# Down weights in 8 KB runs, chunks issued without a landing wait, closing sums after the last activations

## The edit

The down weights are cut so that partition p of a block of 256 rows holds rows 2p and 2p+1, one run of 8 KB instead of two of 4 KB, and `act_sb` is written with even and odd columns apart to match. The wait for the third chunk back before each issue in the loop is gone. In the last expert the preparation of further experts is left out, on TensorE, VectorE and GpSimd. The additions of all four tiles come after the last expert's activations. Before a result copy and before the closing squares ScalarE runs a one-element instruction of the same function. The hunks that are cut only lower the counts in the code for extra blocks.

```diff
--- before.py
+++ after.py
@@ -274,7 +274,7 @@
         w_in_v = w_in[0].rearrange("(j p) c -> p j c", p=P)
         w_out_v = w_out[0].rearrange("(j p) c -> p j c", p=P)
         w_gu_v = w_gate_up[0].rearrange("e (j p) c -> e p j c", p=P)
-        w_dn_v = w_down[0].rearrange("e (j p) c -> e p j c", p=P)
+        w_dn_v = w_down[0].rearrange("e (j p a) c -> e p j (a c)", p=P, a=2)
 
 
         s_x = [sem(f"x_loaded{i}") for i in range(TT)]
@@ -435,8 +435,8 @@
             def dn_chunk(e, c, signal=None):
                 src = w_dn_v[e] if isinstance(e, int) else \
                     w_dn_v[bass.ds(e, 1)].rearrange("a p j c -> (a p) j c")
-                sp.dma_start(dn_slot[:, 2 * c:2 * c + 2, :],
-                             src[:, 2 * c:2 * c + 2, :]).then_inc(signal or dn_loaded[c], 16)
+                sp.dma_start(dn_slot[:, 2 * c:2 * c + 2, :].rearrange("p a b -> p (a b)"),
+                             src[:, c, :]).then_inc(signal or dn_loaded[c], 16)
 
 
 
@@ -447,8 +447,7 @@
                 slot, e = 1 - s, it * 2 + s
                 q = blocks_before(it * 2 + (s + 1))
 
-                n_gu, n_other, n_dn = it * 16 + 16, it * 16 + (16 + 16 * s), it * 32 + (16 * s + 16)
-                for at, (kind, c) in enumerate(load_order):
+                for kind, c in load_order:
                     if kind == "gu" and c % 2 == 0:
 
                         sp.wait_ge(gu_part[c // 2] if c < KT - 2 else gu_done, q)
@@ -457,13 +456,6 @@
                         sp.wait_ge(y_done if c else y_half, q)
                         sp.sem_inc(slot_free, 1)
 
-                    kind_b, c_b = load_order[at - AHEAD]
-                    if kind_b == "dn":
-                        sp.wait_ge(dn_loaded[c_b], n_dn if at < AHEAD else n_dn + 16)
-                    elif at < AHEAD:
-                        sp.wait_ge(gu_loaded[s][c_b], n_other)
-                    else:
-                        sp.wait_ge(gu_loaded[slot][c_b], n_gu + 16)
                     if kind == "gu":
                         gu_chunk(slot, it * 2 + (s + 2), c)
                     else:
@@ -505,7 +497,6 @@
                 if c == 2:
                     sp.wait_ge(y_done, q)
                     sp.sem_inc(slot_free, 1)
-                sp.wait_ge(dn_loaded[c], (NE - 1) * 16)
                 dn_chunk(NE - 1, c)
             for i in range(TT):
                 sp.dma_start(x2_sb[:, i, :], x2_tiles[i]).then_inc(x2_loaded, 16)
@@ -708,7 +699,8 @@
                     u_next = pool.value_load(counts_i[0:1, bass.ds(e + (U_AT + 1), 1)], min_val=0, max_val=2 * NE)
                     rest = pool.value_load(counts_i[0:1, bass.ds(e + C_AT, 1)], min_val=0, max_val=1)
                     count = pool_count(e)
-                    gather(s, it * 2 + (s + 3), pool_count(e + 2))
+                    if not (last and s):
+                        gather(s, it * 2 + (s + 3), pool_count(e + 2))
                     with pool.If(count > HB):
                         scatter(s, 0, u + 2)
                     with pool.If(count > 3 * HB):
...
@@ -857,9 +849,14 @@
                 act.wait_ge(g_ready, n)
                 nc.scalar.activation(s_t[:, h, :], g_t[:, h, :], ACT.Sigmoid, scale=ALPHA).then_inc(sig_ready, 1)
 
+            def use_table(function, at):
+
+                nc.scalar.activation(sm[:, 196 + at:197 + at], zero_col, function)
+
             def take_y(u, n, n_scattered):
 
                 act.wait_ge(scattered[1 if u else 0], n_scattered * 16 + 16)
+                use_table(ACT.Copy, 1 if u else 0)
                 act.wait_ge(y_done, n)
                 w = SUB if u == 2 else 2 * SUB
                 nc.scalar.activation(y_rows[:, 1 if u else 0, 0:w], ps[:, 5 if u else 4, 0:w],
@@ -905,6 +902,7 @@
                         take_y(0, q_all + (i * NB + 2), a_all + i)
                         take_y(1, q_all + (i * NB + 4), z_all + i)
 
+            use_table(ACT.Square, 2)
             act.wait_ge(all_scattered, 1)
             for i in range(TT):
                 act.wait_ge(moe_sum, i + 1)
@@ -1161,7 +1159,9 @@
                 V.tensor_tensor(s_t[:, h, :], g_t[:, h, :], s_t[:, h, :], ALU.mult).then_inc(glu_ready, 1)
                 dve.wait_ge(gu_evac, n)
                 dve.wait_ge(glu_ready, n)
-                V.scalar_tensor_tensor(act_sb[:, h, :], u1_t[:, h, :], 1.0, s_t[:, h, :],
+                V.scalar_tensor_tensor(act_sb[:, h, :].rearrange("p (a n) -> p a n", a=2),
+                                       u1_t[:, h, :].rearrange("p (n a) -> p a n", a=2), 1.0,
+                                       s_t[:, h, :].rearrange("p (n a) -> p a n", a=2),
                                        ALU.add, ALU.mult).then_inc(act_ready, 1)
 
             def take_act(k, n):
@@ -1305,16 +1305,14 @@
                     count = dve_load(e, S)
                     rest = dve_load(e + C_AT, 1)
 
-                    take_parts(s, it * 2 + (s + 3))
-                    token_ids(s)
-                    hot(it * 2 + (s + 3))
-                    dve.wait_ge(scattered[0], a * 16 + 16)
-                    dve.wait_ge(scattered[1], z * 16 + 16)
-                    take_rows(1 - s, it * 2 + (s + 2))
-                    select_bias(1 - s, it * 2 + (s + 1))
-                    if last and s:
-                        with dve.If(n_extra <= 0):
-                            add_rows((0, 1))
+                    if not (last and s):
+                        take_parts(s, it * 2 + (s + 3))
+                        token_ids(s)
+                        hot(it * 2 + (s + 3))
+                        dve.wait_ge(scattered[0], a * 16 + 16)
+                        dve.wait_ge(scattered[1], z * 16 + 16)
+                        take_rows(1 - s, it * 2 + (s + 2))
+                        select_bias(1 - s, it * 2 + (s + 1))
                     with dve.If(count > HB):
                         clamp(0, q + 1)
                         glu(0, q + 1)
@@ -1328,7 +1326,8 @@
                         clamp(2, q + 3)
                         glu(2, q + 3)
                         clamp(3, q + 4)
-                    take_x(it * 2 + (s + 2))
+                    if not (last and s):
+                        take_x(it * 2 + (s + 2))
                     with dve.If(count > HB):
                         take_act(1, q + 2)
                     with dve.If(count > 3 * HB):
@@ -1337,13 +1336,13 @@
                         take_act(3, q + 4)
                     with dve.If(rest > 0):
                         take_act(2, q_next)
-                assert seq.n - n0 == LOOP_DVE
+                assert seq.n - n0 == (LOOP_DVE // 2 if last else LOOP_DVE)
 
             with dve.Fori(0, NE // 2 - 1) as it:
                 two_experts(it, False)
             with dve.Fori(NE // 2 - 1, NE // 2) as it:
                 two_experts(it, True)
-            seq.n, seq.off = n0 + LOOP_DVE * (NE // 2), None
+            seq.n, seq.off = n0 + LOOP_DVE * (NE // 2) - LOOP_DVE // 2, None
 
             dve.wait_ge(extra_ready, 1)
             q_all = dve.value_load(counts_i[0:1, Q_AT + NE:Q_AT + NE + 1], min_val=0, max_val=NB * NE)
...
@@ -1391,10 +1390,7 @@
                 dve.wait_ge(rstd3_done, i + 1)
                 V.scalar_tensor_tensor(x2_sb[:, i, :], x2_sb[:, i, :], rstd_x[:, i:i + 1], fnw_sb,
                                        ALU.mult, ALU.mult).then_inc(out_ready, 1)
-            sums.n = 0
-            with dve.If(n_extra > 0):
-                add_rows((0, 1))
-            add_rows((2, 3))
+            add_rows(range(TT))
             for i in range(TT):
                 dve.wait_ge(last_loaded[i], 16)
                 V.scalar_tensor_tensor(x2_sb[:, i, :], last_sb[:, i, :], gate_last[:, i:i + 1],
@@ -1739,7 +1735,7 @@
                 return (field(4 * s, S), field(4 * s + 1, 1), field(4 * s + 2, NB * NE),
                         field(4 * s + 6, NB * NE), field(4 * s + 3, 2 * NE))
 
-            def expert(it, s, now):
+            def expert(it, s, now, last=False):
                 slot, e = 1 - s, it * 2 + s
                 count, rest, q, q_next, u = now
                 n_dn = it * 32 + (16 * s + 16)
@@ -1753,16 +1749,17 @@
                         rest_up(slot, s, g)
                     with pe.If(count > 3 * HB):
                         pair_up(slot, s, PAIR, g)
-                    if g == 0:
+                    if g == 0 and not last:
                         sum_indices(it * 2 + (s + 2), it * 2 + (s + 3))
-                    if g == 1:
+                    if g == 1 and not last:
                         spread_parts(1 - s, it * 2 + (s + 3))
                 if s == 1:
                     load_rows(it + 1)
                 after = row_of(1) if s == 0 else None
                 with pe.If(count > HB):
                     turn_act(0, q + 1)
-                turn_x(1 - s, it * 2 + (s + 2), it + (s + 1))
+                if not last:
+                    turn_x(1 - s, it * 2 + (s + 2), it + (s + 1))
                 pe.wait_ge(yr_ready, u + 1)
```

(21 more changed lines are left out.)

## The computation

```python
def moe_ffn(h, router_w, router_b, w_gu, b_gu, w_down, b_down):
    hf = h.reshape(512, 1024)
    top_vals, top_idx = lax.top_k(hf @ router_w + router_b, 4)
    gates = jax.nn.softmax(top_vals, axis=-1)
    # rows of hf sorted by expert; for each block xs of rows of one expert e, with gates rgate:
        gu = xs @ w_gu[e] + b_gu[e]                 # (rows, 2048)
        gate = jnp.minimum(gu[:, :1024], 7.0)
        up = jnp.clip(gu[:, 1024:], -7.0, 7.0)
        glu = gate * jax.nn.sigmoid(1.702 * gate)
        y = ((up + 1.0) * glu) @ w_down[e] + b_down[e]
        acc = acc.at[rows].add(y * rgate[:, None])
x = x + attention_and_pool(x) @ w_out
x = x + moe_ffn(rms_norm(x, ffn_norm_w), router_w, router_b, w_gate_up, b_gate_up, w_down, b_down)
return rms_norm(x, final_norm_w)
```

## Where the time went without the edit

| | |
|---|---|
| time, median of 3 | 1346.88 us (1346.76 to 1348.17) |
| profiled execution | 1346.53 us, span 1344.7 us |
| TensorE matmuls busy | 1179.6 us, 88% |
| VectorE, ScalarE, GpSimd busy | 27%, 18%, 12% |
| q1, the queue of the weights | 443.05 MB, 82.1% of 16 engines' span |
| 600 to 800 us | TensorE busy 178.18 of 200 us at a granted clock of 0.95; DMA share 1.00, 404 GB/s |
| 1000 to 1250 us | TensorE busy 236.42 of 250 us, clock 0.95; DMA share 1.01, 408 GB/s |
| chain of work that ended last | DMA 59%, TensorE 31%, VectorE 5% |
| TensorE's longest wait in the last 105 us | 10.0 us, L1680, for VectorE's L1164 |
| chain pieces of down weights near 740 us | 8.56 us from 736.23 us, 9.03 us from 767.71 us |

### Its profile

The page is one execution under the profiler, slowest core; times in us unless marked ns, Lnnn a source line. Parts: engine busy times, 40 slices in busy tenths (PEclk is TensorE's granted clock), DMA queues, the critical chain, the costliest instruction groups (busy, mean ns, idle before and its releaser), DMA issues.

```text
span 1344.7 us, 21346 instructions
## 1 busy us (share of the span) xinstructions
PE 1179.6 (88%) x6498; PEld 442.2 (33%) x6499; DVE 361.7 (27%) x939; ACT 245.2 (18%) x412; POOL 163.3 (12%) x215
## 2 busy tenths in 40 slices
PE   7999999399889979979998689988888999999971
PEld 3444554133333323323333223332222333333320
DVE  3115622621212212212213113121121132212256
ACT  2114520111112112112112102121111121112112
POOL 2553210100000100000010000000000000000002
PEclk9999999599899989989999789998988999989985
DMA  9920093459699999999999999999999999999983
GB/s 323 381 86 8 23 418 154 181 192 380 269 407 403 412 404 410 405 418 417 381 386 417 408 416 405 402 405 397 407 418 402 404 406 410 408 408 410 413 333 135
DMA packets 93991, 466.00 MB, mean 347 GB/s; under 512 B 11083, under 2 KB 11136, under 8 KB 61098
## 3 DMA queue, kind: packets, MB, share of 16 engines
q1 hardware_dynamic: 84080, 443.05, 82.1%
q0 software_dynamic: 7200, 17.06, 3.5%
q10 hardware_dynamic: 2682, 5.54, 1.2%
HBM read 445.68 MB, written 26.87 MB: 351 GB/s over the span
## 4 chain that ended last, share of the span: by engine, by line
DMA 59%; PE 31%; DVE 5%; issue 2%; ACT 2%; SPq 1%; POOL 0%; ACTq 0%; POOLq 0%; DVEq 0%
DMA dn_slot<-in_w_down 19%; DMA gu_slot_a<-in_w_gate_up 19%; DMA gu_slot_b<-in_w_gate_up 18%; PE ps L1662 9%; PE ps L1694 5%; PE ps L1444 4%; PE ps L1529 4%; PE ps L1458 2%; PE ps L1672 1%; PE ps L1521 1%; DMA gu_slot_b<-ys_dram 1%; PE ps L1707 1%; DVE gu_slot_b L1288 1%; DMA ys_dram<-shared,small 1%; ACT gu_slot_a L809 1%
## 5 line engine op out<-in xcount | busy, mean ns | idle before, releaser
L1662 PE MATMUL ps<-gu_slot_a,shared 128*64 128x512 f32 x1152 | 261.5, 595 | 0.0
L1694 PE MATMUL ps<-dn_slot,shared 128*64 128x512 f32 x1024 | 256.3, 641 | 3.2 <-DMA dn_slot<-in_w_down 2.6
L1662 PE MATMUL ps<-gu_slot_b,shared 128*64 128x512 f32 x896 | 205.6, 600 | 0.0
L679 POOL DMA_INDIRECT ys_dram<-shared,small x45 | 46.4, 1031 | 830.7 <-ACT shared L865 830.7
L1662 PEld LDWEIGHTS ps<-gu_slot_a,shared 128*64 128x64 f32 x1152 | 79.0, 136 | 139.5 <-issue 136.1
L1694 PEld LDWEIGHTS ps<-dn_slot,shared 128*64 128x64 f32 x1024 | 74.5, 146 | 130.2 <-issue 127.4
L858 ACT ACTIVATE shared<-shared 128x256 f32<-128x256 f32 x77 | 32.1, 417 | 417.2 <-DVE shared L1153 417.2
L1135 DVE CAST small<-ps 128x3 bf16<-128x3 f32 x34 | 5.6, 164 | 354.5 <-PE ps L1634 354.4
L1662 PEld LDWEIGHTS ps<-gu_slot_b,shared 128*64 128x64 f32 x896 | 61.7, 137 | 110.0 <-issue 107.4
L858 ACT ACT_TABLE_LOAD x45 | 57.7, 1283 | 120.6 <-issue 120.3
L865 ACT ACTIVATE shared<-ps 128x512 f32<-128x512 f32 (+1 forms) x45 | 24.1, 536 | 288.7 <-PE ps L1694 288.6
(11 more groups left out here) (256 smaller groups left out, 957.2 us busy)
## 6 DMA issues: line engine op xcount, KB each, us to landing
gu_slot_b<-in_w_gate_up SPq DMA_DIRECT2D x128, 1024.0 KB, 7.4
gu_slot_a<-in_w_gate_up SPq DMA_DIRECT2D x128, 1024.0 KB, 7.4
dn_slot<-in_w_down SPq DMA_DIRECT2D x128, 1024.0 KB, 7.8
ys_dram<-gu_slot_a SPq DMA_DIRECT2D x1, 10240.0 KB, 53.2
gu_slot_b<-in_w_in SPq DMA_DIRECT2D x4, 2048.0 KB, 17.7
gu_slot_b<-ys_dram SPq DMA_DIRECT2D x6, 1024.0 KB, 16.4
dn_slot<-in_w_out SPq DMA_DIRECT2D x1, 4096.0 KB, 32.4
shared<-in_x SPq DMA_DIRECT2D x4, 512.0 KB, 6.6
```

What stands on the lines that cost most here:

```text
L679: pool.indirect_dma_start(out=ys_quarters if rest else ys_halves, out_offset=bass.IndirectOffsetOnAxis(ap=idx_dst[:, s, u:u + 1], axis=0), ...
L1662: mm = MM(two_ways(ps[PAIR * r:PAIR * r + PAIR, bank, :]), bias_sel[:, s, :] if j < 0 else xe_t[:, j, first:first + PAIR], src[:, :, at:at ...
L1694: mm = MM(out[PAIR * r:PAIR * r + PAIR, :], act_t[:, 2 * u + c, a, PAIR * w:PAIR * w + PAIR], dn_slot[:, k, 2 * SUB * r:2 * SUB * r + 2 * ...
```

## Timing with the edit

Faster: a run takes 1.1% less time than it did.

The changed kernel takes 1332.48 us (median of 6 runs, 1331.15 to 1333.8) against 1347.57 us for the kernel before in the same comparison. One of the six runs of before, 1473.3 us, was disturbed; without it their median is 1346.97 us, and the ratio of the undisturbed runs is 0.9885, 95% interval 0.9871 to 0.9899, or about 15 us. The profiled execution spans 1330.6 us, 14.1 us less than before. The forecast was 1314 us, range 1288 to 1333: the direction was right and the time lies just inside the range, but less than half of the forecast gain came. A gain of 1.15% is also less than the 2% from which a time counts as faster here, so it counts as "same", to which the forecast gave a chance of 0.03.

The account below looks back on a forecast made before the run. The prediction took the stream of expert weights to bound most of the span, with the end also on the critical path: 1346.9 - 27 (8 KB runs) - 6.7 (the end) = 1313 us, predicted as 1314 us, range 1288 to 1333.

Parts of the forecast that it names:

- The price of a 4 KB run: Down weights of some 30 experts: 8 KB runs win at least 0.13 us a chunk, put at 0.22 us, 27 us in all.
- The stream and not TensorE bounds the middle of the kernel: Over most of the span the stream of expert weights binds; TensorE waits for down weights, 53.9 us between 400 and 1240 us.
- The landing wait: Wait before each weight issue: removing it wins little, since the 16 DMA engines are already busy throughout; no size given.
- The end: After the last expert's gate/up sums: closing addition starts 5.4 us earlier, a table load of 1.28 us goes, 6.7 us in all.
- The way to a slower kernel: Deeper queue lands gathers and scatters some 2 us later, TensorE waits in 30 experts, 60 us lost, 1373 us; slower 0.04.

## Looking back

### Why the prediction was right in direction and wrong in size

**Main cause.** The change made the kernel about 15 us faster (ratio 0.9885, 0.9871 to 0.9899), half from the end and half from the weight stream. The changes around the last expert and the loads of ScalarE's function tables alone gave 7.7 us (1341.11 against 1348.78 us), down weights in 8 KB instead of 4 KB runs on top of them another 6.3 us (1334.81 us). Leaving out the landing wait (each issue waited until the third chunk back had landed) gave about 2 us. The forecast of 34 us failed on one term: the weight stream was to give 27 us and gave 6.9 us in the traces (the last expert's first gate/up sum starts at 1260.95 instead of 1267.88 us).

**The price of a 4 KB run: the step that failed.** The prediction sized the gain of 8 KB runs before any run. It took the difference of two medians, 7.8 us from issue to landing for a down chunk and 7.4 us for a gate/up chunk, as the effect of the run length, called a third of it (0.13 us a chunk) the least that could be won, and put 0.22 us, or 27 us for some 120 chunks. With down weights in 8 KB runs and the landing wait kept the down median was still 7.9 us. With the same runs and the gathers and scatters cut to almost nothing it was 7.3 us, like the gate/up chunk's. The difference was the rows of the experts, which cross the same 16 engines while down chunks are under way. The run length by itself, measured with two kernels without rows that differ only in it and in the order of the activations that goes with it, is worth 1295.71 - 1289.54 = 6.2 us, 0.05 us a chunk. In the 10 us windows in which the engines were fully busy these two streamed at 415.3 and 419.5 GB/s, which would be 0.08 us a down chunk (their profiled executions are 7.9 us apart, the medians of four 6.2 us). Either figure is far below 0.22 us. The prediction named gathers and scatters, but took them off only the largest landing times and let the medians stand as a floor.

The Trainium skill, page "DMA: Bandwidth & Descriptors", section "Why small descriptors are slow (HBM only)", gives a fixed overhead of about 3 cycles for each packet beside one cycle for 32 bytes on trn2. An estimate from that page: 131 cycles for 4 KB and 2 x 131 against 259 for 8 KB, 1.1% of a chunk or 0.03 us of 2.5 us. The traces agree in order of size, with 0.05 to 0.08 us measured.

**The stream and not TensorE bounds the middle of the kernel: right.** The prediction held that the 16 DMA engines bound the stretch, although TensorE is busy for 89% of it. The chain of the changed kernel gives TensorE 61%, which reads like the opposite. With half of the gate/up products left out TensorE was busy for 600.5 instead of 770.55 of 840 us, and in the windows in which the engines were fully busy the stream ran at 415.5 GB/s, against 415.4. Work taken off TensorE only closed dry spells: from 400 to 1200 us, dry spells counted, the stream had 415 instead of 410 GB/s. The chain follows the last release; when a chunk lands 27 us after its issue and each takes about 2.5 us, some ten chunks are in the queue, and the last release before an issue is TensorE freeing a place, long before the chunk's turn comes. With the landing wait put back and only some 2 us lost, the chain read DMA 57% and TensorE 32%.

The Trainium skill, same page, section "Where 436 GB/s comes from", names 435 GB/s as the ceiling of the ports to the on-chip memory. The traces agree insofar as no stretch of 200 us here went over 420 GB/s, reached with the rows left out and 8 KB runs. The same section says that for transfers from the chip's main memory a limit of about 358 GB/s binds instead; the one core of these runs streamed at 406 to 420 GB/s, so here the measurement decides against that.

**The landing wait: right in the time, not in the reason.** It was said to hide little, since the DMA engines were busy throughout. With the wait put back the kernel took 1334.81 us, some 2 us more than the whole change by the ratios. But the busy engines were not at a fixed rate: with 4 KB runs and the changes around the last expert in place, the rate in the windows of fully busy engines went from 407.7 to 412.0 GB/s when the wait was left out, and as far when the runs were made 8 KB instead.

**The end: right within 1 us.** 6.7 us were forecast, from idle TensorE time given back and one load of a function table that goes. In the traces the stretch from the last expert's first gate/up sum to the end went from 76.8 to 69.65 us, and the run with these parts alone won 7.7 us. The forecast also had the limit, VectorE: it would be free for its sixteen additions 30.5 us after that sum began (1298.4 - 1267.9) and would reach the first addition of the last expert's rows after 51.7 us (1319.6 - 1267.9). Measured are 30.2 us (1291.17 - 1260.95) and 51.4 us (1312.31 - 1260.95). So 8 us of idle TensorE came back, but the additions that had filled them took a part again.

**The way to a slower kernel: did not come about.** As its strongest rival the prediction had a deeper queue that delays gathers and scatters by some 2 us, for which TensorE then waits in 30 experts. Between 400 and 1240 us a gather landed 7.9 us after its issue with the deeper queue and 7.7 us before; a scatter 5.9 instead of 6.7 us (medians). TensorE waited for gathered rows once in either kernel, for 1.0 us or less.

**What the sum left out.** A faster stream meets the places that TensorE has yet to free, and the forecast put no number on that. In the expert with many tokens near 666 us the DMA share of the window from 664 to 668 us fell to 0.45, where it was 1.00 before. The low shares from 400 to 1240 us cost about 4 us more than before (the shortfall of the 10 us windows below a share of 1.00, against 1.015, sums to 5.3 us before and 9.4 us after). Most of that goes with the removed landing wait: among kernels with the changes around the last expert the shortfall was 4.9 us with 4 KB runs and the wait, 6.1 us with 8 KB runs and the wait, and 8.5 us with 4 KB runs and no wait. Why the wait matters more there than the rate is not shown.

### What to carry to other kernels

Landing times of two streams compare their run lengths only if the same traffic runs beside both; if other transfers fall into one of them, the difference is theirs, and neither its median nor its least is a floor for a gain. A DMA share of 1.00 is not a rate: 8 KB runs and the removed wait each moved it by some 4 GB/s at the same share. How far the rate lies below the best one seen (409.4 against 424 GB/s in 4 us of the kernel before) is a cap for the gain of a layout change, as an estimate, and other traffic shares that gap with the run length. A chain's share of an engine says who released last and not who is the limit: the GB/s of the stretch, with work taken off that engine, say it.

### What the runs showed that was not expected

Runs of 8 KB instead of 4 KB moved the same down weights only 2% to 3% faster (0.05 us of about 2.5 us a chunk by the time, 0.08 us by the rates of the kernels without rows). The rows of the experts cost seven times as much time: 17.05 MB on the queue of the gathers and scatters with them and 0.32 MB without, and the kernel without them was 45 us shorter (1289.54 against 1334.81 us), all of it ahead of the last expert. At 420 GB/s their 16.7 MB alone would be 40 us, so rows cost about what their bytes do. A gather or scatter of almost no rows still took about 6.3 to 6.5 us to land (median, 400 to 1200 us), against 6.8 to 7.9 us with its rows.
